# A three-pass fp32r output projection with streamed weights, and expert sums that start from the residual rows

## The diff under test

The output projection splits `y` and `w_out` into high and low fp32r parts (ScalarE copies, VectorE subtracts) and multiplies them in three passes. Weights come as 128 units of 128x1024 (0.5 MB), five in flight, once for each of the four groups of token tiles: (0, 1, 2), (3, 4), (5, 6), (7, 8). ScalarE evicts the banks. The LayerNorm of a group is cut into pieces, one after every second weight unit of the next group; the rest runs at the end. ScalarE now makes the sums (mean and squares). LayerNorm's output times ALPHA goes straight to ACC, so X1 and nine of the ten clearing DMAs go away; the experts multiply their rows by the second gate, all on VectorE, before they scatter-add them. The final norm loads ACC alone, all nine tiles at once, sums on ScalarE and normalizes on VectorE. The diff is cut to its core; most removed lines, which are in the listing above, are left out.

```diff
+class Paced:
...
+    def upto(self, piece):
+        while self.piece < piece:
+            self.piece += 1
+            next(self.program)
+class OutputRows:
+    PRE, PER = 2, 6
...
+    def pieces(self):
+        for g in self.groups:
+            yield g[0], None, 0
+            yield g[0], None, 1
+            for i, t in enumerate(g):
+                nxt = g[i + 1] if i + 1 < len(g) else None
+                for v in range(self.PER):
+                    yield nxt, t, v
+    def first_loads(self, sp):
+        for t in range(2):
+            self.load_x(sp, t)
+        for c in range(2):
+            sp.dma_start(self.gt[:, c], self.d["MOD"][c, 2 * D:3 * D].partition_broadcast(P)).then_inc(self.gt_in, 16)
+        for dst, name in ((self.lg, "ln1_g"), (self.lb, "ln1_b")):
+            sp.dma_start(dst[:], self.d[name].partition_broadcast(P)).then_inc(self.ln_in, 16)
+        self.load_rows(sp, 0)
...
+    def scalar(self, act):
+        for nxt, t, v in self.pieces():
+            if t is not None and v < 2:
+                at = lambda n: act.wait_ge(self.act_s.sem, self.act_s.at(n, t))
+                col = lambda b: b[:, t:t + 1]
+                rows = self.a[:, t % 4]
+                if v == 0:
+                    act.wait_ge(self.dve_done, self.at("res", t))
+                    self.act_s.done(act.activation(self.x[:, t % 2], rows, ACT.Copy, accum_out=col(self.total)), "sum")
+                    at("sum")
+                    self.act_s.done(act.activation(col(self.mean), col(self.total), ACT.Copy, scale=-1.0 / D), "mean")
+                else:
+                    at("mean")
+                    self.act_s.done(act.activation(self.x[:, t % 2], rows, ACT.Square, bias=col(self.mean), accum_out=col(self.square)), "square")
+                    at("square")
+                    if t == 0:
+                        act.wait_ge(self.eps_set, 1)
+                    self.act_s.done(act.activation(col(self.rstd), col(self.square), ACT.Sqrt, bias=self.epsc[:, 0:1], scale=1.0 / D), "root")
+            yield
+    def vector(self, dve):
+        for nxt, t, v in self.pieces():
+            at = lambda n, t: dve.wait_ge(self.dve_done, self.at(n, t))
+            done = lambda ins: ins.then_inc(self.dve_done, 1)
+            if nxt is not None and v < 2:
+                a, x = self.a[:, nxt % 4], self.x[:, nxt % 2]
+                if v == 0:
+                    dve.wait_ge(self.evicted, self.after[nxt])
+                    dve.wait_ge(self.gt_in, 32)
+                    done(dve.tensor_tensor(a, a, self.gt[:, min(nxt, 1)], ALU.mult))
+                else:
+                    dve.wait_ge(self.x_in[nxt % 2], 16 * (nxt // 2 + 1))
+                    at("gate", nxt)
+                    done(dve.scalar_tensor_tensor(a, x, ALPHA, a, ALU.mult, ALU.add))
+            if t is not None and v >= 2:
+                a, x, col = self.a[:, t % 4], self.x[:, t % 2], lambda b: b[:, t:t + 1]
+                if v == 2:
+                    dve.wait_ge(self.act_s.sem, self.act_s.at("root", t))
+                    done(dve.reciprocal(col(self.rstd), col(self.rstd)))
+                    if t == 0:
+                        dve.wait_ge(self.ln_in, 32)
+                        for par in (self.lg, self.lb):
+                            dve.tensor_scalar(par[:], par[:], ALPHA, None, ALU.mult).then_inc(self.ln_scaled, 1)
+                        dve.wait_ge(self.ln_scaled, 2)
+                    done(dve.scalar_tensor_tensor(a, a, col(self.mean), self.lg[:], ALU.add, ALU.mult))
+                if v == 3:
+                    at("norm", t)
+                    done(dve.scalar_tensor_tensor(a, a, col(self.rstd), self.lb[:], ALU.mult, ALU.add))
+                if v == 4:
+                    at("x1", t)
+                    if t < 2:
+                        dve.wait_ge(self.row_in, 32 * (t + 1))
+                        if t:
+                            at("hs", 0)
+                        dve.tensor_scalar(self.sc[:], self.sc[:], 1.0, 1.0 / ALPHA, ALU.add, ALU.mult).then_inc(self.scaled, 1)
+                        dve.wait_ge(self.scaled, t + 1)
+                    done(dve.tensor_tensor(x, a, self.sc[:], ALU.mult))
+                if v == 5:
+                    at("hs", t)
+                    done(dve.tensor_tensor(x, x, self.sh[:], ALU.add))
+            yield
 def output_projection(nc, d):
+    groups = [(0, 1, 2), (3, 4), (5, 6), (7, 8)]
+    HALF_D = D // 2
+    units = [(g, hf, k) for g in range(len(groups)) for hf in range(2) for k in range(KT)]
+    NU, RAW, NS, NY = len(units), 5, 4, 4
+        yr = s.sb("yr", [P, NY, 3 * P])
+        yH, yL = (s.sb(n, [P, KT, 3 * P], F32R) for n in ("yH", "yL"))
+        wr = s.sb("wr", [P, RAW, HALF_D])
+        wH, wL = (s.sb(n, [P, NS, HALF_D], F32R) for n in ("wH", "wL"))
+        a = s.sb("a", [P, 4, D])
+        rows = OutputRows(nc, d, s, a, groups)
+        bank = [[s.ps(f"bank{i}{b}") for b in range(2)] for i in range(3)]
+        made = [sum(len(groups[u[0]]) for u in units[:n]) for n in range(NU + 1)]
+        width = lambda g: len(groups[g]) * P
+        first = lambda g: groups[g][0] * P
+        def y_unit(n):
+            g, hf, k = units[n]
+            return KT * g + k if hf == 0 else None
+        due, ready = [], [0] + [sum(2 + rows.PER * len(x) for x in groups[:g + 1]) for g in range(len(groups))]
+        for n, (g, hf, k) in enumerate(units):
+            before = due[-1] if due else 0
+            due.append(before + (n % 2 == 0 and before < ready[g]))
         @block.sync
         def _(sp):
+            def load_w(n):
+                g, hf, k = units[n]
+                sp.dma_start(wr[:, n % RAW], d["w_out"][k * P:(k + 1) * P, hf * HALF_D:(hf + 1) * HALF_D]).then_inc(w_in[n % RAW], 16)
+            def load_y(m):
+                g, k = divmod(m, KT)
+                sp.dma_start(yr[:, m % NY, 0:width(g)], d["YT"][k * P:(k + 1) * P, first(g):first(g) + width(g)]).then_inc(y_in[m % NY], 16)
+            for n in range(NY):
+                load_w(n)
+                load_y(n)
+            load_w(NY)
+            rows.first_loads(sp)
+            side = Paced(rows.sync(sp))
+            for n in range(NU):
+                if n + RAW < NU:
+                    sp.wait_ge(wL_made, n + 1)
+                    load_w(n + RAW)
+                m = y_unit(n)
+                if m is not None and m + NY < KT * len(groups):
+                    sp.wait_ge(yL_made, m + 1)
+                    load_y(m + NY)
+                side.upto(due[n])
+            side.finish()
         @block.tensor
         def _(pe):
+            for n, (g, hf, k) in enumerate(units):
+                pe.wait_ge(wL_made, n + 1)
+                if hf == 0:
+                    pe.wait_ge(yL_made, KT * g + k + 1)
+                for i, t in enumerate(groups[g]):
+                    if k == 0 and n:
+                        last_user = groups[g] if hf else groups[g - 1]
+                        pe.wait_ge(rows.evicted, 4 * last_user[0] + (0 if hf else 2 * len(last_user)) + 2 * (i + 1))
+                    lhs = lambda y: y[:, k, i * P:(i + 1) * P]
+                    for j, (y, w) in enumerate(((yH, wH), (yH, wL), (yL, wH))):
+                        for b in range(2):
+                            last = pe.matmul(bank[i][b][:], lhs(y), w[:, n % NS, 512 * b:512 * (b + 1)],
+                                             start=k == 0 and j == 0, stop=k == KT - 1 and j == 2)
+                    last.then_inc(product, 1)
         @block.scalar
         def _(act):
+            def high(n):
+                if n >= NU:
+                    return
+                act.wait_ge(w_in[n % RAW], 16 * (n // RAW + 1))
+                if n >= NS:
+                    act.wait_ge(product, made[n - NS + 1])
+                act.activation(wH[:, n % NS], wr[:, n % RAW], ACT.Copy).then_inc(wH_made, 1)
+                m = y_unit(n)
+                if m is not None:
+                    g, k = divmod(m, KT)
+                    act.wait_ge(y_in[m % NY], 16 * (m // NY + 1))
+                    if g:
+                        act.wait_ge(product, made[n - KT + 1])
+                    act.activation(yH[:, k, 0:width(g)], yr[:, m % NY, 0:width(g)], ACT.Copy).then_inc(yH_made, 1)
+            def evict(n, g, hf):
+                for i, t in enumerate(groups[g]):
+                    act.wait_ge(product, made[n] + i + 1)
+                    if hf == 0 and t >= 4:
+                        act.wait_ge(rows.x1_out[t - 4], 16)
+                        act.wait_ge(rows.dve_done, rows.at("hs", t - 4))
+                    for b in range(2):
+                        at = HALF_D * hf + 512 * b
+                        act.activation(a[:, t % 4, at:at + 512], bank[i][b][:], ACT.Copy).then_inc(rows.evicted, 1)
+            side = Paced(rows.scalar(act))
+            for n in range(2):
+                high(n)
+            for n, (g, hf, k) in enumerate(units):
+                high(n + 2)
```

(224 more changed lines are left out.)

33 lines of the change are left out of this document (6 added, 27 removed).

## The program it belongs to

```python
x = layer_norm(ALPHA * x + gt1 * (y @ w_out[l]), ln1_g[l], ln1_b[l])
h = x * (1 + sc2) + sh2
m = ec_moe(h, router_w[l], exp_w_gate[l], exp_w_up[l], exp_w_down[l])
x = layer_norm(ALPHA * x + gt2 * m, ln2_g[l], ln2_b[l])
```

## Where the time went without the edit

| | |
|---|---|
| time, median of 3 runs | 4881.59 us (4875.7 to 4890.86) |
| the profiled execution's own time | 4867.74 us |
| its span | 4865.9 us |
| mean granted TensorE clock | 0.923 |
| TensorE, VectorE, ScalarE, GpSimd busy | 86%, 51%, 34%, 10% |
| HBM traffic over the span | 184 GB/s |

### One profiled run, no edit

The page is one execution under the profiler, slowest core; times in us unless marked ns, Lnnn a source line. Parts: engine busy times, 40 slices in busy tenths (PEclk is TensorE's granted clock), DMA queues, the critical chain, the costliest instruction groups (busy, mean ns, idle before and its releaser), DMA issues. The chain is left out here.

```text
span 4865.9 us, 88841 instructions
## 1 busy us (share of the span) xinstructions
PE 4202.4 (86%) x38989; PEld 3319.6 (68%) x38989; DVE 2496.0 (51%) x3098; ACT 1672.4 (34%) x2082; POOL 463.1 (10%) x404
## 2 busy tenths in 40 slices
PE   4499999999966898899669999649999999999980
PEld 1499999999965565788544444637777777777760
DVE  2500144444454554466653223376666666666658
ACT  0211133333323454233330000125555555555540
POOL 0300011111110111101010000000100100110004
PEclk7699999999987999899879999579999999999995
DMA  8522233333336674433265211628888898888866
GB/s 318 210 64 68 68 106 115 109 115 108 106 109 188 216 236 156 126 95 96 91 209 206 80 69 60 244 102 291 297 308 293 292 302 293 300 294 300 289 228 252
DMA packets 607610, 901.67 MB, mean 185 GB/s; under 512 B 155042, under 2 KB 376638, under 8 KB 580718
## 3 DMA queue, kind: packets, MB, share of 16 engines
q1 hardware_dynamic: 566492, 807.91, 48.6%
q10 hardware_dynamic: 31524, 50.42, 3.2%
q0 software_dynamic: 9216, 37.75, 3.1%
HBM read 748.83 MB, written 147.11 MB: 184 GB/s over the span
## 5 line engine op out<-in xcount | busy, mean ns | idle before, releaser
L2878 DVE TENSOR_TENSOR ex_lo<-moe_raw,ex_hi 128x2048 fp32r<-128x2048 f32 x384 | 879.9, 2292 | 410.3 <-ACT ex_hi L2814 410.1
L2814 ACT ACTIVATE ex_hi<-moe_raw 128x2048 fp32r<-128x2048 f32 x384 | 735.4, 1915 | 573.1 <-PE ex_bank L2756 353.8
L794 PE MATMUL feat_acc<-proj_hH,feat_wH 128*128 128x384 f32 x2112 | 717.5, 340 | 17.6 <-DVE feat_wL L763 10.4
L794 PE MATMUL feat_acc<-proj_hH,feat_wL 128*128 128x384 f32 x2112 | 708.0, 335 | 0.0
L794 PE MATMUL feat_acc<-proj_hL,feat_wH 128*128 128x384 f32 x2112 | 707.9, 335 | 0.0
L2353 PE MATMUL op_acc<-op_w,op_yT 128*128 128x512 f32 x1152 | 497.2, 595 | 25.4 <-DMA op_w<-in_w_out 25.4
L2353 PEld LDWEIGHTS op_acc<-op_w,op_yT 128*128 128x128 f32 x1152 | 219.7, 191 | 302.3 <-issue 302.3
L794 PEld LDWEIGHTS feat_acc<-proj_hH,feat_wH 128*128 128x128 f32 x2112 | 397.8, 188 | 23.7 <-DVE feat_wL L763 10.8
L763 DVE TENSOR_TENSOR feat_wL<-proj_raw,feat_wH 128x1024 fp32r<-128x1024 f32 (+1 forms) x88 | 106.7, 1214 | 579.2 <-ACT feat_wH L731 578.8
L794 PEld LDWEIGHTS feat_acc<-proj_hL,feat_wH 128*128 128x128 f32 x2112 | 398.0, 188 | 0.0
L794 PEld LDWEIGHTS feat_acc<-proj_hH,feat_wL 128*128 128x128 f32 x2112 | 397.8, 188 | 0.0
(11 more groups left out here) (476 smaller groups left out, 6349.3 us busy)
## 6 DMA issues: line engine op xcount, KB each, us to landing
moe_raw<-in_w_gate SPq DMA_DIRECT2D x256, 512.0 KB, 6.7
moe_raw<-in_w_up SPq DMA_DIRECT2D x256, 512.0 KB, 8.9
moe_raw<-in_w_down SPq DMA_DIRECT2D x256, 512.0 KB, 6.8
md_slab<-in_w_mod SPq DMA_DIRECT2D x64, 1024.0 KB, 5.6
proj_raw<-in_w_in SPq DMA_DIRECT2D x86, 512.0 KB, 3.8
mod_slab<-in_w_mod SPq DMA_DIRECT2D x8, 4096.0 KB, 30.9
scratch_FEAT<-feat_out ACTq DMA_DIRECT2D x43, 576.0 KB
op_w<-in_w_out SPq DMA_DIRECT2D x4, 4096.0 KB, 26.8
```

The lines of the kernel that those rows point to most:

```text
L794: last = pe.matmul(acc[n % 2][:, g, 0:SEG], a[:, part, t, :], b[:, k, cols], start=k == 0 and j == 0, stop=k == KT - 1 and j == 2)
L2814: act.activation(hi[:, n % NS], raw[:, n % NRAW], ACT.Copy).then_inc(hi_made, 1)
L2878: dve.tensor_tensor(lo[:, n % NS], raw[:, n % NRAW], hi[:, n % NS], ALU.subtract).then_inc(lo_made, 1)
```

## On the chip

Run time went down by 2.6%.

The changed kernel takes 4753.45 us (median of 4 runs, 4739.31 to 4774.82) against 4878.75 us: a ratio of 0.9742 (95% interval 0.9696 to 0.9789), 125 us less. It lies in the forecast range (4712 to 4778), 11 us above the likeliest case. The profiled execution took 4739.31 us.

The account below looks back on a forecast made before the run. The prediction took TensorE to set the projection's time, with splitting and LayerNorm narrowly fitting beside it. About 85 us from the projection and 55 from the final norm, the rest about zero, made 140 us less: 4742 us, range 4712 to 4778.

Parts of the forecast that it names:

- The products: Projection: 576 f32 products at 0.86 us become 1728 fp32r ones at 0.229 us, 396 us; TensorE saves about 101 us.
- The start of the projection: Projection's first units: little of the 25.4 us weight wait returns, since TensorE loses some 25 us behind queued rows.
- The cause named: Projection's start: 8 MB of rows queued ahead of the sixth weight unit, at about 200 to 250 GB/s, costing some 25 us.
- the forecast's queue: Projection's start: 8 MB of rows stand ahead of the sixth weight unit, so TensorE loses some 25 us there.
- Stalls and evictions: Projection: splitting and LayerNorm fit narrowly beside the products, about 5.3 against 5.5 us; 6 us allowed for stalls and bank evictions.
- The tail: Projection's end: the last group leaves two tiles of LayerNorm uncovered where one was; 10 us added.
- The final norm: Last stage: about 5.3 us a tile instead of 11.1, near 72 us instead of 127, 55 us less.
- The rest: Clearing DMAs and the experts' eviction: off TensorE's path, about zero.
- The strongest way to slower: Projection: conversion waits keep TensorE at its lower clock throughout, 396 us more, near 5130 us; slower given 0.03.
- Doubled products: Projection at the lower clock throughout: products take twice as long, costing 396 us more, a time near 5130 us.

Follow-up runs that it names:

- its copy: The changed kernel run once more, unaltered, to see how far its stages repeat: 4752.15 us, ratio 0.9726.

## Review

### Why the prediction was right

The main cause of the 125 us is two savings of about equal size, and both were forecast: the projection's f32 products became three cheaper fp32r passes (stage 537.4 to 471.8 us), and the final norm lost most of its VectorE work (127.5 to 59.7 us). The forecast was 140 us, of which 85 in the projection and 55 in the final norm; its range of 4712 to 4778 us held the 4753. That the total came within 11 us of the likeliest 4742 is partly luck: the projection gave 19 us less than forecast, and the final norm 13 more.

**The products.** The forecast took 0.86 us for an f32 product and 0.229 us for an fp32r one, 101 us less for all. In the changed kernel pairs follow every 0.453 us once the clock is up, 1728 products in 392 us: 105 less. With one f32 pass put back and all the streaming and weaving kept, the stage took 545.5 us, 8 more than before the change. So the whole gain of that stage comes from the passes, which are worth 73.7 us in this structure. The Trainium skill, in "FP8 and Floating Point Precision", section "TensorE Precision Notes", gives true f32 four passes through the array; by these traces one f32 product costs 0.86 / 0.227 = 3.8 times an fp32r one.

**The start of the projection** was forecast to come out even: 25.4 us of waiting saved, some 25 us lost behind 8 MB of rows queued ahead of the sixth weight unit. It nearly did, with both sides much smaller. The first product follows the first DMA issue by 7.0 us instead of 16.7 (8.7 of the 25.4 us lay ahead of the stage), and a wait of 10.8 us, with about 2.7 us lost to the lower clock behind it, gives that back. The cause named is shown: with those loads spread over later units that wait went, and the stage took 458.5 us instead of 471.8. But TensorE stopped one unit earlier than the forecast's queue says. Only four slices of `y` were in flight, and the fifth stood behind the same rows.

**Stalls and evictions: the mis-sized term.** The forecast allowed 6 us for them behind the start. They cost 17.4 us in waits and about 9 us in slower products. (431.8 us of products, less 392, less 28.2 of all waits, leaves 11.6 us, of which 2.7 stand behind the 10.8 us wait.) At the first product and after the waits of 10.8, 6.5 and 3.2 us the pairs followed every 0.85 us instead of 0.453, which makes 8 of the 11.6 us; the rest is small delays between pairs. The 26 us in place of 6 are why the stage gave 66 and not 85. The error was to weigh VectorE's busy time against TensorE's and to leave the order of DMA issues out: SyncE waits for the modulated rows and for their store before it goes on to the next weights. Ahead of the 6.5 us wait it issued no weights for 11.9 us, with five units in flight, and 2 MB of modulation rows went ahead of the next ones. Moving the row traffic to another queue cut the waits from 28 to 20 us and the stage to 463.2 us, but the two-buffer chain of X0 and H2 rows then held VectorE at the same place, so the order of SyncE's issues isn't the only limit. What the 2 MB add was not tested apart.

**The tail**, the LayerNorm of two tiles instead of one after the last product, was forecast at 10 us more and grew by 9.5: from the last product to routing's first load it is 33.1 us instead of 23.6.

**The final norm: also mis-sized, the other way.** The forecast had ScalarE set the pace at 5.3 us a tile. ScalarE's operations for a tile take 4.58 us, and VectorE's two passes and reciprocal set 4.71, against 11.1 before; the stage gave 68 instead of 55. The pace makes only about 4 of the 12 us by which the stage undercut the forecast 72. The rest is the first loads and the last store: 11.0 us to VectorE's first operation and 4.9 behind its last, 16 where the forecast left 24. With the statistics put back on VectorE a tile took 7.84 us, the stage 27 us more and the kernel 26, so that about 27 of the 68 us come from moving them, and the rest from the residual, gate and loads that are gone, which no run separates. Part of the old pace was GpSimd's gating: VectorE's first normalizing pass took 3.15 us before (median, 2.35 to 4.98), and takes 2.33 now that GpSimd is still. In the kernel before the gating ended at 4801.78 us, and the pass that began meanwhile ended 2.15 us later:

```profile
4795.46 6.32 POOL L2975 TENSOR_TENSOR fn_m<-fn_m,fn_gt 128x2048 f32<-128x2048 f32 x1 [4.78 <-DMA fn_m<-scratch_ACC]
```

```profile
4800.78 3.15 DVE L3009 SCALAR_TENSOR_TENSOR fn_x<-fn_x,fn_mv,fn_lg 128x2048 f32<-128x2048 f32 x1
```

The Trainium skill, in "SBUF — State Buffer", section "SBUF: two separate sides", says that these two engines share a port pair which one of them holds for a whole instruction; these rows agree, though no run here gated alone.

**The rest**, routing without the clearing DMAs and the experts' eviction, was forecast at zero. Routing is 4.7 us shorter in the profile, but over six profiles with the same code it moved between 170 and 182 us. The experts take 1502 to 1506 us in seven profiles against 1500 in the one of before; with the old experts behind the new projection it was 1504.7, so the eviction on VectorE doesn't look like the cause, which stays open. The strongest way to slower, the lower clock all through the projection, did not come: the granted clock was 0.93 of full speed there. (Doubled products would have given 4742 + 396, 5138 us rather than the 5130 named.)

### What to carry to other kernels

Price a product by what the same shape costs elsewhere in the trace, then look for waits in the order in which one engine issues its DMAs: a store that must land ahead of a reload also holds back the weights behind it. Count every operand that is in flight, not only the largest: here four slices of `y` ran out before five units of weights. Where a stage streams its operands, bulk loads that are needed later belong behind the first units and spread out; that was worth 13 us of the stage here. A stage of elementwise passes is priced by the busiest engine's time for one tile. Moving work to an idle engine pays in full while that engine's own time for a tile stays shorter, as ScalarE's 4.58 us against VectorE's 4.71 did.

### What the runs showed of the hardware

In the six profiles with the three passes nine of TensorE's waits lasted 3.1 to 3.5 us. Six of them were followed by products at the lower clock (0.85 us a pair instead of 0.453), and three by products at the higher one. The same wait of 3.5 us kept the higher clock in the changed kernel, and in its copy, at 5.3 us, it did not. With all nine tiles loaded at once the final norm moved 351 GB/s, against 255 before and about 290 in the experts.
